# One 2 MB gate/up transfer per step in place of two of 1 MB, in an encoder kernel with a mixture of experts

## What was changed

The two raw buffers of a step become one tile of 2 MB, filled by one transfer that raises one semaphore. The transfer is issued when the low parts of both halves of step s-2 are done; before, the first half was issued at the first of the two. ScalarE waits for the one semaphore ahead of both halves. The copies, subtractions, matmuls and bytes are the same.

```diff
-    f_rg = [[r(f"raw_gu{i}{j}", [P, 4, 2 * FB]) for j in range(2)] for i in range(2)]
+    f_rgs = [r(f"raw_gu{i}", [P, 2, 4, 2 * FB]) for i in range(2)]
+    f_rg = [[x[:, j, :, :] for j in range(2)] for x in f_rgs]
...
-        raw_g = [[sem(f"raw_g{i}{j}") for j in range(2)] for i in range(2)]
+        raw_g = [sem(f"raw_g{i}") for i in range(2)]
...
             def load_g(s, par, rows):
-                for i in range(2):
-                    sp.wait_ge(lo_g, s * 2 + (i + 1))
-                    sp.dma_start(f_rg[par][i][:, :, :], rows(i)).then_inc(raw_g[par][i], 16)
+                sp.wait_ge(lo_g, s * 2 + 2)
+                sp.dma_start(f_rgs[par][:, :, :, :], rows).then_inc(raw_g[par], 16)
...
             def expert_gu(e, f):
-                return lambda i: a["moe_gu"][bass.ds(e, 1), f, i].rearrange("o p k f -> (o p) k f")
+                return a["moe_gu"][bass.ds(e, 1), f].rearrange("o i p k f -> (o p) i k f")
...
             def hi_gu(s, par):

                 for i in range(2):
-                    act.wait_ge(raw_g[par][i], s * 8 + (16 - 8 * par))
+                    act.wait_ge(raw_g[par], s * 8 + (16 - 8 * par))
                     act.wait_ge(gu_done, s * 2 + 2)
                     copy(f_hg[par][:, 4 * i:4 * i + 2, :], f_rg[par][i][:, 0:2, :])
                     copy(f_hg[par][:, 4 * i + 2:4 * i + 4, :], f_rg[par][i][:, 2:4, :]).then_inc(hi_g, 1)
```

More of the change, by code:

```diff
@@ L406, in ffn_g @@
             def ffn_g(s):
-                load_g(s, s % 2, lambda i: a["ffn_gu"][s % FFN_STEPS, i])
+                load_g(s, s % 2, a["ffn_gu"][s % FFN_STEPS].rearrange("i p k f -> p i k f"))
             ffn_g(0)
@@ L488, in second_loads @@
                 sp.wait_ge(gu_done, s * 2 + 4)
-                load_g(s + 1, 1, lambda i: a["moe_gu"][0, 1, i])
+                load_g(s + 1, 1, a["moe_gu"][0, 1].rearrange("i p k f -> p i k f"))
                 sp.wait_ge(down_done, s + 1)
@@ L503, in experts @@
                         by_count(sp, n, lambda kind: expert_loads(e, nxt, sfirst, kind == FEWER))
-            load_g(S_MOE, 0, lambda i: a["moe_gu"][0, 0, i])
+            load_g(S_MOE, 0, a["moe_gu"][0, 0].rearrange("i p k f -> p i k f"))
             sp.wait_ge(ss_ready, 4 * NT)
```

## What the kernel has to compute

```python
def swiglu(h, w_gate, w_up, w_down):
    return (jax.nn.silu(h @ w_gate) * (h @ w_up)) @ w_down

def moe(h, router, w_gate, w_up, w_down):
    t = h.reshape(-1, D)                       # 512 x 1024
    logits = (t @ router).astype(jnp.float32)
    top_val, top_idx = lax.top_k(logits, 2)
    ...
    for e in range(8):                         # w_gate[e], w_up[e]: 1024 x 2048, w_down[e]: 2048 x 1024
        y = y + combine[:, e:e + 1] * swiglu(t, w_gate[e], w_up[e], w_down[e])

# layer 0: h = h + mla(rmsnorm(h)); h = h + swiglu(rmsnorm(h), ...)   hidden width 2816
# layer 1: h = h + swa(rmsnorm(h)); h = h + moe(rmsnorm(h), ...)
# out = rmsnorm(h)
```

## Baseline

| what | value |
|---|---|
| median of 3 runs | 1608.16 us |
| the profiled execution's own time | 1611.01 us |
| its span in the profile | 1609.0 us |
| PE busy | 1485.0 us (92%) |
| DVE busy | 1040.4 us (65%) |
| ACT busy | 859.5 us (53%) |
| mean granted TensorE clock | 0.962 |
| gate/up loads of the experts | 130 of 1024 KB, median 7.5 us from issue to landing |
| gate/up loads of the dense stage | 44 of 1024 KB, median 5.0 us |
| `hi_gu` copies on ACT | 348, mean 1054 ns |
| `lo_gu` subtractions on DVE | 348, mean 1220 ns |
| chain that ended last | PE 83%, DVE 6%, ACT 4%, DMA 3%, issue 3% |
| DMA `raw_gu<-in_moe_gu` on that chain | 2% of the span |

### Profiler output for the unedited kernel

The page is one execution under the profiler, slowest core; times in us unless marked ns, Lnnn a source line. Parts: engine busy times, 40 slices in busy tenths (PEclk is TensorE's granted clock), DMA queues, the critical chain, the costliest instruction groups (busy, mean ns, idle before and its releaser), DMA issues.

```text
span 1609.0 us, 22137 instructions
## 1 busy us (share of the span) xinstructions
PE 1485.0 (92%) x7738; PEld 1126.8 (70%) x7739; DVE 1040.4 (65%) x1607; ACT 859.5 (53%) x1378; POOL 43.4 (3%) x46
## 2 busy tenths in 40 slices
PE   6999899999999999979995998999999999998990
PEld 3677577888878888866554666776678788886760
DVE  3577646455565455566525775776779898897773
ACT  2455515344444334355523666665677777776652
POOL 1000000000000000000001000001000001000000
PEclk9999999999999999989985999999999999999995
DMA  6200234645355541110023766666689898896654
GB/s 246 79 0 1 86 150 157 222 174 190 132 210 185 207 165 62 53 57 1 1 85 150 294 255 257 254 235 275 256 338 424 344 411 363 352 423 263 254 196 185
DMA packets 54936, 321.36 MB, mean 200 GB/s; under 512 B 7776, under 2 KB 8672, under 8 KB 21088
## 3 DMA queue, kind: packets, MB, share of 16 engines
q1 hardware_dynamic: 50128, 307.54, 48.9%
q0 software_dynamic: 4752, 13.11, 2.2%
HBM read 312.24 MB, written 12.58 MB: 202 GB/s over the span
## 4 chain that ended last, share of the span: by engine, by line
PE 83%; DVE 6%; ACT 4%; DMA 3%; issue 3%; ACTq 0%; SPq 0%; DVEq 0%; POOL 0%; POOLq 0%
PE PS L550 21%; PE PS L552 20%; PE PS L551 20%; PE PS L875 4%; PE PS L755 3%; PE PS L728 2%; DMA raw_gu<-in_moe_gu 2%; PE PS L565 2%; PE PS L637 2%; PE PS L699 2%; PE PS L859 1%; DVE lo_gu L1345 1%; ACT hi_gu L979 1%; PE PS L896 1%; PE PS L842 1%
## 5 line engine op out<-in xcount | busy, mean ns | idle before, releaser
L1345 DVE TENSOR_TENSOR lo_gu<-raw_gu,hi_gu 128x1024 fp32r<-128x1024 f32 x348 | 405.9, 1220 | 82.1 <-ACT hi_gu L979 81.0
L979 ACT ACTIVATE hi_gu<-raw_gu 128x1024 fp32r<-128x1024 f32 x348 | 342.8, 1054 | 38.0 <-DMA raw_gu<-in_moe_gu 30.0
L550 PE MATMUL PS<-hi_gu,xT_hi 128*128 128x512 f32 x864 | 349.0, 404 | 5.3 <-DVE xT_lo L1345 5.3
L551 PE MATMUL PS<-lo_gu,xT_hi 128*128 128x512 f32 x864 | 340.3, 394 | 0.0
L552 PE MATMUL PS<-hi_gu,xT_lo 128*128 128x512 f32 x864 | 340.1, 394 | 0.0
L1345 DVE TENSOR_TENSOR lo_down<-raw_down,hi_down 128x1024 fp32r<-128x1024 f32 x172 | 205.3, 1220 | 86.2 <-ACT hi_down L979 86.1
L550 PEld LDWEIGHTS PS<-hi_gu,xT_hi 128*128 128x128 f32 x864 | 164.7, 191 | 39.3 <-DVE xT_lo L1345 6.3
L552 PEld LDWEIGHTS PS<-hi_gu,xT_lo 128*128 128x128 f32 x864 | 164.3, 190 | 36.1
L551 PEld LDWEIGHTS PS<-lo_gu,xT_hi 128*128 128x128 f32 x864 | 164.7, 191 | 32.2
L979 ACT ACTIVATE hi_down<-raw_down 128x1024 fp32r<-128x1024 f32 x172 | 174.7, 1050 | 1.7 <-DMA raw_down<-in_moe_down 1.0
L550 PE MATMUL PS<-hi_down,hT_hi 128*128 128x512 f32 x432 | 172.5, 399 | 2.6 <-DVE hT_lo L1345 2.6
(11 more groups left out here) (240 smaller groups left out, 1812.8 us busy)
## 6 DMA issues: line engine op xcount, KB each, us to landing
raw_gu<-in_moe_gu SPq DMA_DIRECT2D x130, 1024.0 KB, 7.5
raw_down<-in_moe_down SPq DMA_DIRECT2D x64, 1024.0 KB, 7.8
raw_gu<-in_ffn_gu SPq DMA_DIRECT2D x44, 1024.0 KB, 5.0
raw_down<-in_ffn_down SPq DMA_DIRECT2D x22, 1024.0 KB, 4.8
w_qkv<-in_swa_w_qkv SPq DMA_DIRECT2D x6, 1024.0 KB, 8.5
swa_wo<-in_swa_w_o SPq DMA_DIRECT2D x2, 2048.0 KB, 7.8
y<-expert_rows SPq DMA_DIRECT2D x4, 1024.0 KB, 9.3
mla_wo<-in_mla_w_o SPq DMA_DIRECT2D x1, 3072.0 KB, 10.7
```

The lines of the kernel that those rows point to most:

```text
L550: pe.matmul(dst, xh, wh, start=start, stop=False)
L551: pe.matmul(dst, xh, wl, start=False, stop=False)
L979: return act.activation(dst, src, ACT.Copy)
L1345: return tt(dst, src, hi.bitcast(F32), ALU.subtract)
```

## Measured

Run time went up by 2.3%.

The kernel after took 1644.78 us (median of 4 runs, 1643.56 to 1646.63) against 1608.34 us for the kernel before beside it: ratio 1.0234, 95% interval 1.0221 to 1.0247, so 36 us slower. The forecast was 1623 us with a range up to 1636.

The account below looks back on a forecast made before the run. TensorE was taken to bound the kernel, waiting for weights in the experts. The terms gave 1608 + 10 + 2 + 5 = 1625 us, taken as 1623 because part of a stall may be made up; range 1612 to 1636.

Parts of the forecast that it names:

- later issue costs little: Issue of the first half's load: being later costs little where a queue stands ahead of it; no time added.
- The second step: Second step of four experts with the few group: one half's two subtractions add 2.4 us each, 9.8 us.
- the other steps of an expert with the few group: Some 25 steps besides the second: the split ends just in time for the matmul, 0.1 us each, 2 us.
- The experts of one tile: Four experts with DMA over 90% busy: split 1.2 us late for TensorE, counted once per expert, 5 us.
- The way to the other side: DMA waits of the chain: one large transfer lands over 2 us earlier, about 1603 us; faster given 0.06.

## Looking back

### Why the prediction was wrong in size

**The direction and the cause held.** The prediction said that TensorE bounds the kernel and that with one semaphore the first half's split can't overlap with the second half's transfer. That is the main cause of the measured outcome: with two 1 MB transfers issued as before, and nothing altered but that ScalarE waits for both ahead of its first copy (the joint wait), the kernel took 1641.65 us against 1609.65 us, 32.0 of the 36 us. Issuing the first half later, by itself, gave 1608.75 us against 1609.65. So the predicted "later issue costs little" held. What is left for the larger transfer, between two transfers with both edits (ratio 1.0204) and the one transfer of 2 MB (1.0234), isn't resolved.

**The Trainium skill bears on it.** "Perfetto Trace Analysis", section "DMA Optimizations", says that larger transfers use the bandwidth better, of transfers under 2 KB above all, and that smaller ones may let work start sooner where the DMA engines are generally idle. This case's traces bear out that smaller ones let work start sooner, though the engines were not idle: most was lost in the experts with the few group, where they were 59 to 67% busy in the kernel before. From 1 to 2 MB the first brought nothing even where they were 92 to 93% busy: the last three experts of one tile moved 377 to 382 GB/s before and 367 to 372 after, and with two transfers and the joint wait at most 370.

**The second step, priced at 2.4 us for each of four experts, 9.8 us in all: the wait right, the price short.** These are the four experts with more than 128 tokens, whose rest, the few group, goes through small fp32 matmuls that read the raw weights. The load awaited in their second step can't be issued before the step ahead has read the buffer, so TensorE was already waiting for it, and one half's two subtractions of 1.22 us came on top. TensorE's wait grew by 10.8 us over the four (7.2 to 18.0), the steps by 13.2 us. With the joint wait in the second step alone the kernel took 1623.83 us against 1607.56, 16.3 us, and the second steps of its trace grew by 12.0 us. What the term lacked is the lower clock: TensorE's same work took 3.7 us longer in that kernel (1485.0 to 1488.7 us), and in the kernel after the few group's down product behind the stall took 1.71 us in place of 1.07 and the next matmuls started 0.43 us apart in place of 0.23.

**The step that failed: that the other steps of an expert with the few group cost only 0.1 us each, 2 us in all.** That was right for the steps in the middle (11.91 to 12.27 us, before 11.94) and was taken for all of them. The last step has another order. There the few group's transpose follows at once, without the 5.8 us of the next gate/up product that hide the lateness in every other step. VectorE and ScalarE were some 2.4 us late in all of them; only there did TensorE need them: it waited 1.66 us for the few group's hidden product, then some matmuls ran at the 1.2 GHz level, and each of four experts lost 2.9 to 3.3 us, 12.4 us in all, of which the sum had nothing. With the joint wait in the last step alone (ScalarE's last two steps written out), the same four waits of 1.65 us appeared and the kernel took 1615.93 us against 1607.48. The 6.6 us of waits came in every kernel with a joint wait there and the order of before; the slower matmuls did not: with the joint wait in all steps but the first two, three of the four stretches lost only 1.7 to 1.8 us. To move the awaited product ahead on VectorE did not bring the time back (1642.5 us): the wait went on to the low parts of the next expert's rows, 1.82 us.

**The experts of one tile, priced at 1.2 us each, 5 us in all: right in kind, short in size.** They lost 1.6 to 2.3 us each, 7.7 us. The wait was at the transposes of `hidden`, which stands behind the low parts in VectorE's order. It was 1.15 to 1.19 us, the size that was computed, but two steps ahead of the step from which it was computed; at that step itself it was 0.34 us, so the size agreed by luck. In three of the four experts there were both waits (the second 0.34, 0.62 and 0.34 us), and TensorE's work took some 0.4 us longer in each. Counting one stall per expert, on the ground that a stall lets the transfers catch up, was one too few in those three.

**The clock was no term of the sum.** TensorE's busy time grew from 1485.0 to 1495.2 us with the same matmuls, 10.2 of the 32.6 us between the spans; the mean granted clock went from 0.962 to 0.956. The Trainium skill ("TensorE: Matmul & The Clock Gate", section "What's actually happening") says that TensorE's clock is at half rate by default and that activity releases it; the stretch at a granted clock of 0.50 behind a stretch in which TensorE had worked 0.34 us of 2 agrees. The fall can't be forecast from the wait alone: with the joint wait in all steps but the first two, TensorE worked 0.35 us of 2 at the same place, and the clock stayed at 1.00.

**The sum as it came out.** The medians moved by 36.4 us, the profiled spans by 32.6: 13.2 + 12.4 + 7.7 + about 2 for the other steps, less 2.5 us ahead of the experts, of which 2.2 were there before the first gate/up load was issued and are not the change's. The nearly 4 us between medians and spans lie in the spread of the runs: the profiled execution of before was above its median (1611.01 against 1608.34), that of after below (1643.56 against 1644.78).

**The way to the other side**, that one large transfer would land over 2 us earlier than the second half had, did not come: in the second step of the first expert the 2 MB landed 7.7 us after their issue where the second half had landed 7.3 us after the issue of the first.

### What to carry to other kernels

A semaphore is the unit in which a consumer can start: before two transfers are merged, look whether the first one's consumer works while the second is still on its way, for that overlap is lost wherever the load is awaited. Engines off the critical path that become later are harmless only as long as every step hides it; read the first, the second and the last step of a loop by themselves, since their order differs from the steady one. Expect that slower matmuls can follow a stall of TensorE; here its longer busy time was a third of the loss (10.2 of 32.6 us), though not every stall had them.

### What the runs showed of the hardware that was not expected

- A stall of 1.7 us can cost more than itself, and the same stall need not. Behind the wait of 1.66 us in the last step of the first expert the granted clock was 0.50 from 977 to 979 us, and matmuls of 512 columns started 0.43 us apart in place of 0.23. With the joint wait in all steps but the first two, the same wait of 1.65 us stood there, and the clock stayed at 1.00.
- So the waits alone don't tell what the clock adds. From the first expert on TensorE was busy 679.2 us before, 684.2 us with the joint wait in the last step alone, and 679.0 us with it in all steps but the first two, though both have the same 6.6 us of waits behind the last steps. Each number is of one execution, and what decides it wasn't tried.
- A transfer of 2 MB in place of two of 1 MB, over 92% busy DMA engines, did not raise the rate (367 to 372 GB/s, with two transfers and the joint wait 364 to 370). In the second step of the first expert it landed 0.4 us later than the second of two had; its one issue took 0.37 us on the queue where two took 0.92.
